# Memory keys and values beside the last attention group, scaled queries, one Exp per tile, two score tiles among the gates

### Which function is being tuned?

```python
h = _rms(x, mix_norm)
mq, gates = columns of h @ w_in
mk, mv = jnp.split(_rms(mem, mem_norm) @ mem_w_kv, 2, axis=-1)   # 256 memory rows
mq = _rms(mq.reshape(B, S, 4, 256), mem_q_norm)
mk = _rms(mk.reshape(B, M, 4, 256), mem_k_norm)
s = jnp.einsum('bshd,bmhd->bhsm', mq, mk) / 16
p = softmax(s); mo = p @ mv; mem_out = mo.reshape(B, S, 1024) @ mem_w_o
g = sigmoid(gates + b_gate)                                       # three branches
merged = g0 * ret_out + g1 * diff_out + g2 * mem_out
x = x + merged @ w_out
```

### What does the change do?

- The key and value projections of the memory rows leave Mem's query loop. They run on TensorE behind pairs 130 to 144, one behind every second pair, all in one bank (ps7), with their ScalarE, GpSimd and VectorE work at matching places. The memory rows are squared, scaled and turned two pairs earlier, and the key and value weights are loaded ahead of the query weights; the second query weight is loaded last.
- VectorE multiplies each query by its reciprocal norm as it copies it out of its bank, head by head. Before, the norm was a scale of the Exp.
- One Exp covers all four heads of a tile (1024 columns); its sums are a reduction on VectorE instead of four accumulations. The copies of the folded products move to ScalarE, those of the values to VectorE.
- The folded products stand behind tiles 0 to 7, and the scores of tiles 14 and 15 behind the second and fourth gate of Out2. The first two loads of Out2 are issued at tile 10 and 12 instead of both at 12.
- Buffers move to make room. The query buffers now overlay the last outputs of Diff, so VectorE's first query waits for the last turned block.

```diff
-    def pe(self, e):
+    def pe(self, e, mem):
         self.scores(e, 0)
         for I in range(160):
             if I + 1 < 160:
@@ -1229,6 +1229,8 @@
             f = self.filler(I)
             if f:
                 self.proj(e, *f)
+            if I >= 130:
+                mem.beside_pe(e, I - 130)
...
         for I in range(160):
-            if I == 126:
+            if I == 124:
                 mem.act_rows(e)
             for a in range(2):
...
+            if I >= 131:
+                mem.beside_act(e, I - 131)
...
     def dve(self, e, mem):
         self.dve_init(e)
         for I in range(160):
-            if I == 128:
+            if I == 126:
                 mem.dve_rows(e)
+            if I == 130:
+                mem.dve_gains(e)
...
+            if I >= 131:
+                mem.beside_dve(e, I - 131)
...
-            if I == 127:
+            if I == 125:
                 mem.pool_rows(e)
...
-            if 121 <= I < 126:
-                mem.prefetch(e, I - 121)
+            if I > 120:
+                mem.beside_pool(e, I - 121)
...
         for I in range(160):
             if I == 120:
                 mem.sp_rows(e)
-            if I == 129:
+            if I == 127:
                 mem.sp_turn_rows(e)
+            if I >= 132:
+                mem.beside_sp(e, I - 132)
...
-        parts = [(k.dr["mem_q"][0], 4096), (k.dr["mem_q"][1], 4096), (k.dr["mem_kv"][0], 4096), (k.dr["mem_kv"][1], 4096),
-                 (k.dr["mem_kv"][2], 4096), (k.dr["mem_kv"][3], 4096), (k.dr["mem_o"][0], 4096), (k.dr["mem_o"][1], 4096)]
-        self.loads = Loads(k, parts, [2 * S8, 5 * S8, S8, 3 * S8, 4 * S8, 0, 3 * S8, 4 * S8])
-
-    def prefetch(self, e, n):
-
-        if n == 0:
-            e.wait_ge(self.k.sem("d_pv"), 64)
-            e.wait_ge(self.k.sem("x_pv"), 120)
-        self.loads.start(e, n)
+        parts = [(k.dr["mem_kv"][0], 4096), (k.dr["mem_kv"][1], 4096), (k.dr["mem_kv"][2], 4096), (k.dr["mem_kv"][3], 4096),
+                 (k.dr["mem_q"][0], 4096), (k.dr["mem_q"][1], 4096), (k.dr["mem_o"][0], 4096), (k.dr["mem_o"][1], 4096)]
+        self.loads = Loads(k, parts, [S8, 3 * S8, 4 * S8, 2 * S8, 5 * S8, 2 * S8, 3 * S8, 4 * S8])
+
+    def beside_pe(self, e, m):
+
+        if m % 2 == 0 and m < 8:
+            self.keys(e, m // 2)
+        elif m % 2 == 0 and m < 16:
+            self.vals(e, m // 2 - 4)
+
+    def beside_act(self, e, m):
+        if m % 2 == 0 and m < 8:
+            self.act_keys(e, m // 2)
+
+    def beside_dve(self, e, m):
+        if m % 2 == 1 and m < 9:
+            self.dve_keys(e, m // 2)
+        elif m % 2 == 0 and 8 <= m < 16:
+            self.dve_vals(e, m // 2 - 4)
...
+    def beside_pool(self, e, m):
+
+        k = self.k
+        if m == 0:
+            e.wait_ge(k.sem("d_pv"), 64)
+            e.wait_ge(k.sem("x_pv"), 120)
+        if m < 5:
+            self.loads.start(e, m)
+        if m % 2 == 0 and 10 <= m < 18:
+            j = m // 2 - 5
+            c = j % 2 * 4 + j // 2 * 2
+            e.wait_ge(k.sem("m_ks"), j + 1)
+            self.factor(e, self.kss[:, c:c + 2], 1.0 / 256.0, EPS, "m_kf", "m_kf0", j + 1)
+        if m == 19:
+            e.wait_ge(k.sem("m_pk"), 4)
+            self.loads.start(e, 6)
+        if m == 23:
+            e.wait_ge(k.sem("m_pv"), 2)
+            self.loads.start(e, 7)
+        if m == 27:
+            e.wait_ge(k.sem("m_pv"), 4)
+            self.loads.start(e, 5)
...
     def queries(self, e, t):
         k = self.k
         for half in range(2):
             n = 2 * t + half
-            w = self.loads.tile(half, [128, 8, 512])
+            w = self.loads.tile(4 + half, [128, 8, 512])
             if t == 0:
-                self.loads.wait(e, half)
+                self.loads.wait(e, 4 + half)
                 e.wait_ge(k.sem("x_e"), 320)
             if t >= 2:
-                e.wait_ge(k.sem("m_qb"), n - 3)
+                e.wait_ge(k.sem("m_qb"), t - 1)
             for kk in range(8):
                 ins = e.matmul(k.ps[t % 2 * 2 + half], k.HT[:, kk, t * 128:(t + 1) * 128], w[:, kk, :],
                                start=kk == 0, stop=kk == 7)
             ins.then_inc(k.sem("m_p"), 1)
 
...
+    def keys(self, e, j):
+        k, n, mt = self.k, j // 2, j % 2
+        if j == 0:
+            e.wait_ge(k.sem("m_mt"), 32)
+            e.wait_ge(k.sem("d_v"), 64)
+        else:
+            e.wait_ge(k.sem("m_kb"), j)
+        if mt == 0:
+            self.loads.wait(e, n)
+        w = self.loads.tile(n, [128, 8, 512])
+        for kk in range(8):
+            ins = e.matmul(k.ps[7], self.MNT[:, kk, mt * 128:(mt + 1) * 128], w[:, kk, :], start=kk == 0, stop=kk == 7)
+        ins.then_inc(k.sem("m_pk"), 1)
+
+    def vals(self, e, i):
+        k = self.k
+        if i == 0:
+            e.wait_ge(k.sem("m_kb"), 4)
+        else:
+            e.wait_ge(k.sem("m_vt"), i)
+        if i % 2 == 0:
+            self.loads.wait(e, 2 + i // 2)
+        w = self.loads.tile(2 + i // 2, [128, 8, 512])
+        for c in (2 * i, 2 * i + 1):
             for kk in range(8):
-                ins = e.matmul(k.ps[4 + c // 2 % 2][:, c % 2 * 256:c % 2 * 256 + 256], w[:, kk, c % 4 * 128:c % 4 * 128 + 128],
+                ins = e.matmul(k.ps[7][:, c % 2 * 256:c % 2 * 256 + 256], w[:, kk, c % 4 * 128:c % 4 * 128 + 128],
                                self.MNT[:, kk, :], start=kk == 0, stop=kk == 7)
-            if c % 2 == 1:
-                ins.then_inc(k.sem("m_pv"), 1)
+        ins.then_inc(k.sem("m_pv"), 1)
 
     def folded(self, e, i):
 
@@ -1558,9 +1600,10 @@
         if i % 8 == 0:
             self.loads.wait(e, 6 + i // 8)
         w = self.loads.tile(6 + h // 2, [128, 4, 1024])
-        if i < 2:
-            e.wait_ge(k.sem("m_vt"), 3 + i)
-        else:
+        if i == 0:
+            e.wait_ge(k.sem("m_vt"), 4)
...
@@ -1572,29 +1615,23 @@
         e.wait_ge(k.sem(f"m_qt{t % 3}"), 16 * (t // 3 + 1))
         if t == 0:
             e.wait_ge(k.sem("m_kt"), 64)
+        else:
+            e.wait_ge(k.sem("m_e"), t)
         for h in range(4):
-            if t > 0 and h % 2 == 0:
-                e.wait_ge(k.sem("m_e"), 4 * (t - 1) + h + 2)
             for c in range(2):
                 ins = e.matmul(k.ps[6 + h // 2][:, h % 2 * 256:h % 2 * 256 + 256], self.MQT[t % 3][:, 2 * h + c, :],
                                self.MKT[:, 2 * h + c, :], start=c == 0, stop=c == 1)
-            ins.then_inc(k.sem("m_s"), 1)
+        ins.then_inc(k.sem("m_s"), 1)
 
     def pe(self, e):
         for t in range(NT):
             self.queries(e, t)
-            if t == 1:
-                self.keys(e)
-            if t == 2:
-                self.vals(e)
-            if t >= 4:
-                for i in range(2):
-                    if 2 * (t - 4) + i < 16:
-                        self.folded(e, 2 * (t - 4) + i)
+            if t < 8:
+                self.folded(e, 2 * t)
+                self.folded(e, 2 * t + 1)
             if t >= 3:
                 self.scores(e, t - 3)
-        for t in range(13, NT):
-            self.scores(e, t)
+        self.scores(e, 13)
...
     def act_queries(self, e, t):
-        k = self.k
+
+        k = self.k
+        if t == 0:
+            e.wait_ge(k.sem("x_pv"), 160)
         for half in range(2):
             e.wait_ge(k.sem("m_p"), 2 * t + half + 1)
             for h in range(2 * half, 2 * half + 2):
-                e.drain()
-                ins = e.activation(self.JQ, k.ps[t % 2 * 2 + half][:, h % 2 * 256:h % 2 * 256 + 256], AF.Square,
-                                   accum_out=k.ss[:, t * 4 + h:t * 4 + h + 1])
+                junk = k.BTm[:, 2 * h:2 * h + 2, t * 128:(t + 1) * 128]
+                if h == 3 and t == 0:
+                    junk = self.JK[0].rearrange("p (a b) -> p a b", a=2)
+                if h == 3 and t == 1:
+                    e.wait_ge(k.sem("x_o"), 32)
+                ins = e.activation(junk,
+                                   k.ps[t % 2 * 2 + half][:, h % 2 * 256:h % 2 * 256 + 256].rearrange("p (a b) -> p a b", a=2),
+                                   AF.Square, accum_out=k.ss[:, t * 4 + h:t * 4 + h + 1])
             ins.then_inc(k.sem("m_qs"), 1)
 
...
+    def act_keys(self, e, j):
+        k, n, mt = self.k, j // 2, j % 2
+        e.wait_ge(k.sem("m_pk"), j + 1)
+        if j == 0:
+            e.wait_ge(k.sem("m_mt"), 32)
+        for hh in range(2):
+            c = mt * 4 + n * 2 + hh
+            e.drain()
+            ins = e.activation(self.JK[hh], k.ps[7][:, hh * 256:hh * 256 + 256], AF.Square, accum_out=self.kss[:, c:c + 1])
+        ins.then_inc(k.sem("m_ks"), 1)
+
+    def act_folded(self, e, i):
+        k, h, mt, nh = self.k, i // 4, i // 2 % 2, i % 2
+        e.wait_ge(k.sem("m_pw"), i + 1)
+        e.activation(self.VW[:, 2 * h + mt, nh * 512:nh * 512 + 512], k.ps[4 + i % 2], AF.Copy).then_inc(k.sem("m_vw"), 1)
 
     def act_exp(self, e, t):
         k = self.k
-        e.wait_ge(k.sem("m_qf"), t + 1)
```

(194 more changed lines are left out.)

4 lines of the change are left out of this document (1 added, 3 removed).

### What does the profiler show before the change?

How to read it: one execution, slowest core, us unless ns; L and a number is a source line. 1 busy time by engine, 2 the same in 40 slices (tenths; PEclk the granted TensorE clock), 3 DMA queues, 4 the chain that set the end, 5 groups by cost and what they waited for, 6 DMA issues and landing times.

```text
span 2536.6 us, 38779 instructions; the slowest of 8 cores (2508.1 to 2536.6 us)
## 1 busy us (share of the span) xinstructions
PE 2311.8 (91%) x12848; PEld 1110.9 (44%) x12848; DVE 1230.2 (48%) x1974; ACT 872.9 (34%) x1524; POOL 564.7 (22%) x862
## 2 busy tenths in 40 slices
PE   1799999999999999997888887797999889999998
PEld 0344444444444444444444444544444334444443
DVE  2564333566566652434666666544121444334346
ACT  2111111245555552214666666755211221111113
POOL 2100000111111111433555555232344210000002
PEclk9999999999999999998999999998999989999999
DMA  9803330663352423223121112688112792321303
GB/s 214 139 8 50 50 51 3 133 141 57 56 76 38 71 51 58 43 42 61 25 48 26 26 26 64 89 115 142 26 26 34 141 158 34 50 35 16 50 1 133
DMA packets 281248, 165.35 MB, mean 65 GB/s; under 512 B 196448, under 2 KB 271584, under 8 KB 280928
## 3 DMA queue, kind: packets, MB, share of 16 engines
q0 software_dynamic: 76032, 76.55, 20.6%
q1 hardware_dynamic: 201424, 73.22, 14.7%
q10 hardware_dynamic: 3600, 13.11, 2.0%
HBM read 175.42 MB, written 16.78 MB: 76 GB/s over the span
## 4 chain that ended last, share of the span: by engine, by line
PE 73%; DMA 7%; DVE 6%; issue 3%; DVEq 3%; POOL 3%; ACT 3%; SPq 1%; ACTq 0%; POOLq 0%
PE pp L464 12%; PE pp L489 12%; PE pp L472 12%; PE pp L701 8%; DMA sb_HT<-sb_AR 4%; PE pp L1823 4%; PE pp L942 4%; PE pp L697 4%; PE pp L1167 4%; PE pp L1845 2%; PE pp L1843 2%; DMA sb_AR<-sb_AR 2%; PE pp L926 2%; PE pp L1218 2%; ACT sb_W L1253 1%
## 5 line engine op out<-in xcount | busy, mean ns | idle before, releaser
L464 PE MATMUL pp<-sb_HT,sb_W 128*128 128x512 bf16 x1408 | 337.6, 383 | 57.1 <-DMA sb_HT<-sb_AR 57.1
L515 ACT ACTIVATE sb_AR<-pp 128x512 f32<-128x512 f32 x176 | 105.1, 597 | 789.9 <-PE pp L464 789.9
L472 PE MATMUL pp<-sb_HT,sb_W 128*128 128x512 bf16 x1408 | 335.0, 381 | 2.8 <-DVE sb_X L1953 2.8
L489 PE MATMUL pp<-sb_W,sb_MT 128*128 128x512 bf16 x1408 | 317.0, 380 | 10.5 <-DVE sb_X L557 8.3
L551 DVE TENSOR_TENSOR sb_MT<-sb_AR,pp 128x512 bf16<-128x512 f32 x176 | 120.9, 687 | 408.3 <-PE pp L472 406.8
L557 DVE SCALAR_TENSOR_TENSOR sb_X<-pp,sb_X 128x512 f32<-128x512 f32 x384 | 259.5, 690 | 53.0 <-PE pp L489 52.9
L1253 ACT ACTIVATE sb_W<-pp 128x1024 bf16<-128x1024 f32 (+1 forms) x320 | 265.0, 908 | 36.2 <-PE pp L1196 21.4
L464 PEld LDWEIGHTS pp<-sb_HT,sb_W 128*128 128x128 bf16 x1408 | 138.6, 99 | 227.0 <-issue 64.4
L701 PE MATMUL pp<-sb_W,sb_HT 128*128 128x512 bf16 x1024 | 232.4, 381 | 0.0
L1167 PE MATMUL pp<-sb_W,sb_HT 128*128 128x512 bf16 (+1 forms) x1024 | 194.9, 337 | 30.8 <-DVE sb_X L1294 14.5
L489 PEld LDWEIGHTS pp<-sb_W,sb_MT 128*128 128x128 bf16 x1408 | 136.1, 98 | 183.5 <-issue 25.3
(11 more groups left out here) (167 smaller groups left out, 2945.0 us busy)
## 6 DMA issues: line engine op xcount, KB each, us to landing
sb_W<-out POOLq DMA_DIRECT2D x16, 768.0 KB, 7.2
sb_W<-ffn_g POOLq DMA_DIRECT2D x10, 1024.0 KB, 11.7
sb_W<-ffn_u POOLq DMA_DIRECT2D x10, 1024.0 KB, 14.0
sb_W<-ffn_d POOLq DMA_DIRECT2D x10, 1024.0 KB, 9.4
xs<-sb_X SPq DMA_DIRECT2D x16, 512.0 KB, 4.0
y<-sb_MT SPq DMA_DIRECT2D x16, 512.0 KB, 2.6
sb_AR<-xs ACTq DMA_DIRECT2D x13, 512.0 KB, 8.9
sb_X<-x ACTq DMA_DIRECT2D x12, 512.0 KB, 9.2
```

The source lines that it names most:

```text
L464: ins = e.matmul(ps[u % 2], wg[:, kk, c * 128:(c + 1) * 128], k.HT[:, kk, tb * 512:(tb + 1) * 512], start=kk == 0, stop=kk == 7)
L472: ins = e.matmul(ps[2 + u % 2], wu[:, kk, c * 128:(c + 1) * 128], k.HT[:, kk, tb * 512:(tb + 1) * 512], start=kk == 0, stop=kk == 7)
L489: ins = e.matmul(ps[4 + o % 4], self.AT[p % 2][:, c, j // 2 * 128:(j // 2 + 1) * 128], wd[:, c, j % 2 * 512:(j % 2 + 1) * 512], start=c == ...
L515: e.activation(self.SG[u % 3], k.ps[u % 2], AF.Silu).then_inc(k.sem("f_sg"), 1)
```

### What were the times without the change?

| what | value |
|---|---|
| median of 3 runs | 2538.35 us (2535.16 to 2545.45) |
| profiled execution, its own time | 2538.68 us |
| its span, slowest core (7) | 2536.6 us |
| spans of the eight cores | 2508.1 to 2536.6 us |
| TensorE busy | 2311.8 us (91%) |
| VectorE busy | 1230.2 us (48%) |
| ScalarE busy | 872.9 us (34%) |
| GpSimd busy | 564.7 us (22%) |
| mean granted TensorE clock | 0.976 |

### What happened to the run time?

Change in run time: +1.2%.

The changed kernel is slower: the ratio to the kernel before is 1.0115 (95% interval 1.0093 to 1.0136, 24 to 35 us more); the medians are 2566.44 us (2558.07 to 2584.85) after and 2541.14 us before. The profiled execution took 2584.85 us. In it cores 0 and 1 left the first SwiGLU block some 25 us later than the other cores did; the change does not touch that block. So I compare stages, as the median of the eight cores. Some executions fall into a slower state, in which the cores of one die show a lower granted clock; only the others are compared.

A forecast was written before the change was run, and what follows sets the result against it. The prediction took TensorE's in-order stream to set the end where the change acts; plus 29 us in group 3 and minus 23 us in Mem made plus 6 us, hence 2545 us, range 2522 to 2564.

The forecast's parts named there:

- the sum for group 3: Group 3, where the key and value projections now stand: matmuls, row wait and VectorE's merges together cost plus 29 us.
- The moved matmuls: Group 3: key and value matmuls sit in an in-order stream whose scores feed Exp, so about 12 of 14 us show.
- Wait for the turned memory rows: Group 3, first key projection: with the rows turned two pairs earlier, TensorE still waits about 12 us for them.
- Waits for VectorE's key and value copies: Group 3: VectorE's merges ahead of the key and value copies add about 5 us.
- Behind the group: Mem, after group 3: it shrinks from 115.0 to about 92 us, minus 23, with about 16 us of waits remaining.
- tile 2: Mem: a 5 us wait at this tile, since VectorE's first query now waits for the last turned block.
- VectorE's pace: Mem's later tiles: 4 us of waits, as VectorE's scaling, sum and division need about 5 us and TensorE 4.3.
- the last turned queries: Among the gates after Mem: 6 us of waiting for these queries.
- the clock: Mem: a lower clock costs 1 us.

### Why was the prediction wrong?

The prediction was 2545 us, 6 us more than before, range 2522 to 2564, with no change within 0.5% likeliest; the kernel is 1.15% slower and its median of 2566.44 lies just above the range. It was a sum over two places: plus 29 us in group 3, the last 40 pairs of the attention branch Diff, where the key and value projections now stand, and minus 23 us behind it, in the memory branch (Mem) and the gates and output products after it (Out2). Measured as medians of the eight cores, these are plus 41 and minus 16. The directions held, the sizes did not.

**Main cause.** Key and value projections placed in the in-order stream of group 3 cost that group 41 us (92.2 to 133.3), and Mem got back only 26 us, part of which Out2 gave up again. With the keys, the values, the folded products behind them and the loads put back, and the other half of the change kept (scaled queries, one Exp per tile, the last two score tiles among the gates), the ratio to the kernel before was 0.9992 (0.9976 to 1.0008) and the group took 92.0 us. So that half costs nothing that these runs can tell. Against this kernel, moving keys and values adds 41.3 us to the group and takes 12.3 us off Mem and 1.4 off Out2.

**The step that failed.** It is the sum for group 3: 12 us of waiting for the turned memory rows, 12 us of matmuls and 5 us of waiting for VectorE's key and value copies. On core 7, where the group grew by 41.6 us, the rows took 16.1 us, the copies 9.8, and the matmuls 20.9 us of busy time, of which 5.2 came back from older waits that became shorter: 15.7 us net. Each of the three terms was 4 to 5 us too small. For the matmuls the sum had no term for the lower clock behind a wait in this group; it made the pieces 20.7 us long instead of 15.1.

**The moved matmuls.** The prediction let 12 of 14 us show. In the changed kernel the eight pieces took 20.7 us on core 7, since behind a wait three of them ran at 3.57 us instead of 1.9, at the lower of the two clock levels, and one at 2.43, in part at that level (granted clock 0.83 over the group, 0.91 before). In a kernel with the projections ten pairs later, leaving out seven eighths of these matmuls, 12.1 us at full clock, made the group 14.1 us shorter; on core 7 TensorE's busy time fell by 14.6 us and its idle time stayed at 35 us. Nothing of them had been hidden. The 24 us that TensorE is idle in the group before were hardly room: on core 7 the waits for Exp stayed at 13 us with the projections in (13.1 and 12.8), and only those for block copies fell, from 9.8 to 5.4. My reading is that an inserted projection pushes back the next scores, on which the next Exp waits.

**Wait for the turned memory rows.** The prediction put it at 12 us. Its own rows give more: the later one landed at 1615 us, 5 us earlier is 1610, and the first key projection was due at 1591, which makes 19 us. In the changed kernel the rows were due at 1578 us and TensorE waited 16.1 us for them, because they landed 11.8 to 17.8 us after their issue beside 5 MB of weights. With three of the five weight loads issued later they landed after 6.2 to 7.2 us, the wait was 4.2 to 5.4 us on the eight cores, the group fell from 133.3 to 121.2 us and the ratio from 1.0115 to 1.0043. The mechanism was right, the size short. The Trainium skill, DMA: Bandwidth & Descriptors, section "Issuing engines are not separate DMA queues", states that transfers started by different engines run on the same 16 DMA engines and interleave. The trace agrees: rows turned by SyncE slowed beside loads issued by GpSimd, at a DMA share of 1.21 in the stretch.

**Waits for VectorE's key and value copies.** The prediction put them at 5 us. On core 7 of the changed kernel TensorE waited 4.6 us for one key copy and 5.2 us for two value copies; in the trace each stands behind VectorE's work on a finished block, as predicted. With the projections ten pairs later and seven eighths of their matmuls left out, these waits are 11.8 us, which is most of the 14.6 us by which that kernel's group is longer than before. No run takes them away, so their price is read from the trace.

**A second wait that I did not see.** The load of the gain vectors is queued behind the memory rows, and VectorE stood 15.6 us for it at pair 130. In the changed kernel this lies beside TensorE's own wait: TensorE went on at 1594.2 us, VectorE at 1595.3, and VectorE then waited 3.7 us for TensorE. It showed when the projections were put ten pairs later: TensorE no longer waited for the rows, but 14.7 us for VectorE's copies of a block, and the group took 137.0 us. With the multiplication of the gains moved as well it took 120.9 us, 12.4 less than in the changed kernel.

**Behind the group.** Predicted were minus 23 us; Mem took 26 less and Out2 9.5 more. The single waits were sized well: 5 us predicted and 4.9 measured at tile 2, 4 and 3.6 (2.6 and 1.0) for VectorE's pace, 6 and 6.2 for the last turned queries. The term that failed is the clock, for which I allowed 1 us. The waits of 4.9, 2.6 and 6.2 us were followed by matmuls at the lower level: two query tiles at 5.30 us instead of 3.62, scores at 1.86 instead of 1.04, four gates at 7.83 us, in all some 5 us on core 7. There was also a wait of 1.3 us for the single Exp. The gain in Mem is in part a shift: one of the last score tiles waited 10.7 us at Mem's end before, and one now waits 6.2 us among the gates; Out2 also runs 1.7 us of scores. In the kernel with keys and values put back, Mem is 13.5 us shorter and Out2 10.9 us longer.

**What stays open.** Why the last turned queries are late was read from the trace only (Out2's weights are loaded at the same time); no run moved those loads. The folded products and Out2's first loads, which the change issues earlier, were not moved by themselves.

### What carries over to other kernels?

Idle time on an engine with one in-order stream need not be room for other work: where it is made of waits for another engine that waits in turn, the added work may only push those waits back. Here 14 us of matmuls went into a group with 24 us of idle time and took 20.7 us, and the old waits shrank by only 5. Before work is placed early, look up in the trace when its inputs land, not when they are issued, and do so for every engine that joins in, since a small operand queued behind the large one can hold a second engine. When a wait is moved or split, count the matmuls behind each piece at the lower clock level too.

### What did the runs show of the hardware?

- Two turns of 128 x 1024 bf16 from SBUF to SBUF landed 6.2 and 7.2 us after their issue beside two weight loads of 1 MB in flight or just done, 11.8 and 17.8 us beside five, and a 128 x 512 turn with quiet DMA engines landed after 2.4 us.
- A gain load of 256 KB landed 13.4 us after its issue in the same burst of five.
- After 16.1 us without matmuls TensorE ran the next eight 128x512 matmuls in 3.57 us against 1.89 us, and after 4.6 us without them in 3.57 us as well; after 2.5 us without them sixteen 128x256 matmuls took 2.43 us against 1.91.
